# A macaron decoder block on eight cores: far-half squares summed in PSUM, another order of GpSimd's weight splits and of the gated inputs, and scores whose two heads alternate

## The edit

- The far half's first square goes to PSUM (bank 6), and six of its seven sums are written there; only the last goes to `acc2` in SBUF. Before, all sums were in SBUF.
- GpSimd multiplies the gates of pairs 0 and 1 first, then waits until all eight low parts of the far half are written, then splits six units (q0 to q3, k0, k1), the gate of pair 2, k2 and k3, the gate of pair 3, and the v units. Before, it split q0 and q1 ahead of the gate of pair 1.
- ScalarE applies the sigmoid of pair 1 ahead of q0 and q1, and the sigmoids of pairs 2 and 3 between the k units.
- VectorE does all low parts of the far half, then the linear unit of pair 1, then all seven sums of squares, then the taps. Before, the linear unit of pair 1 came after 20 taps of pair 0. The later steps between the taps get other places.
- The scores of a pair of heads: the two heads lie in partitions 0 to 63 and 64 to 127. Before, all six matmuls of one head came before those of the other; now each matmul of the first head is followed by that of the second, into another bank.

```diff
+        far_total = ps[:, 6, 64:64 + HALF]
@@ add_squares
-                if d == 1:
+                if ph == "proj" and t == 1:
+                    eng.wait_ge(m["acc"], 7 * t + d - 1)
+                    eng.tensor_tensor(total if d == DT - 1 else far_total, far_total, square[d % 4], ALU.add).then_inc(m["acc"], 1)
+                elif d == 1:
@@ GpSimd
             sigmoid_scaled(0)
-            lo_part(U_Q)
-            lo_part(U_Q + 1)
             sigmoid_scaled(1)
-            for n in range(U_Q + 2, U_V):
+
+            pool.wait_ge(norms["proj"]["lo1"], 8)
+            for n in range(U_Q, U_Q + 6):
                 lo_part(n)
             sigmoid_scaled(2)
+            lo_part(U_Q + 6)
+            lo_part(U_Q + 7)
+            sigmoid_scaled(3)
             lo_part(U_V)
-            sigmoid_scaled(3)
@@ ScalarE
-                nc.scalar.activation(squares[ph][d % 4], h[:, d, th(t)], ACT.Square).then_inc(m["sq"], 1)
+                out_square = far_total if ph == "proj" and t == 1 and d == 0 else squares[ph][d % 4]
+                nc.scalar.activation(out_square, h[:, d, th(t)], ACT.Square).then_inc(m["sq"], 1)
...
+            sigmoid(1)
             hi_part(U_Q)
             hi_part(U_Q + 1)
-            sigmoid(1)
             for d in range(4, DT):
                 square("proj", 1, d)
...
-            for n in range(U_K, U_V):
-                hi_part(n)
+            hi_part(U_K)
+            hi_part(U_K + 1)
             sigmoid(2)
+            hi_part(U_K + 2)
+            hi_part(U_K + 3)
+            sigmoid(3)
             hi_part(U_V)
-            sigmoid(3)
@@ VectorE
-            between = {(0, 20): lambda: linear_unit(1), (1, 8): lambda: conv_gate(2),
-                       (1, 24): lambda: linear_unit(2), (2, 2): lambda: conv_gate(3), (2, 14): lambda: linear_unit(3),
-                       (2, 22): lambda: inverse("proj", 1), (3, 4): query_sums, (3, 14): query_norm, (3, 22): lambda: key_sums(0)}
+            between = {(0, 26): lambda: conv_gate(2), (1, 4): lambda: conv_gate(3), (1, 14): lambda: linear_unit(2),
+                       (2, 4): lambda: linear_unit(3), (2, 8): lambda: inverse("proj", 1), (2, 20): query_sums, (3, 2): query_norm,
+                       (3, 20): lambda: key_sums(0)}
...
-            add_squares(dve, "proj", 1, range(1, 4))
             for d in range(4, DT):
                 norm_lo("proj", 1, d)
-            add_squares(dve, "proj", 1, range(4, DT))
+            linear_unit(1)
+            add_squares(dve, "proj", 1)
@@ TensorE
-            def score(n):
-                p, rows = n // 2, slice(DH * (n % 2), DH * (n % 2) + DH)
+            def scores(p):
                 pe.wait_ge(qs["lo"], 1)
                 pe.wait_ge(ks["lo"], KT)
-                if n == 1:
+                if p == 0:
                     pe.wait_ge(v_lo, 2)
-                if n >= 2:
-                    pe.wait_ge(s_masked, n - 1)
+                else:
+                    pe.wait_ge(s_masked, 2 * p)
                 for c in range(0, KEYS, 512):
                     w = min(512, KEYS - c)
-                    mm = three(ps[:, score_bank(n) + c // 512, 0:w], qh[rows, p, :], ql[rows, p, :], kh[rows, p, c:c + w], kl[rows, p, c:c + w],
-                               True, True)
-                mm.then_inc(s_done, 1)
+                    for i, (q, k) in enumerate(((qh, kh), (qh, kl), (ql, kh))):
+                        for e in range(2):
+                            rows = slice(DH * e, DH * e + DH)
+                            mm = nc.tensor.matmul(ps[:, score_bank(2 * p + e) + c // 512, 0:w], q[rows, p, :], k[rows, p, c:c + w],
+                                                  start=i == 0, stop=i == 2)
+                            if c + w == KEYS and i == 2:
+                                mm.then_inc(s_done, 1)
```

More of the change, by code:

```diff
@@ L1925, in _ @@
             v_tile(2)
[L1926 to L1931, removed]
+            scores(0)
+            v_tile(3)
+            scores(1)
+            v_tile(4)
+            scores(2)
             v_tile(5, range(4))
-            score(6)
-            score(7)
+            scores(3)
             v_tile(5, range(4, DT))
```

## The program it belongs to

```python
h = h + 0.5 * _swiglu(_rms(h, ffn1_norm[l]), ...)          # first feed-forward
u = _rms(h, mix_norm[l]) @ w_in[l]                         # phase "proj": sums of squares, then one projection
q, k, v, ca, cg = jnp.split(u, ...)                        # 512 columns each
q = _rms(q.reshape(B, S, 8, 64), q_norm[l])                # 8 heads of 64
k = _rms(k.reshape(B, S, 8, 64), k_norm[l])
attn = ...  # three dilated windows over keys, softmax, times v
glu = ca * jax.nn.sigmoid(cg)                              # Conformer half
y = causal depthwise conv of glu, 31 taps; + conv_b; layernorm; silu
h = h + concat([attn, conv]) @ w_out[l]
h = h + 0.5 * _swiglu(_rms(h, ffn2_norm[l]), ...)          # second feed-forward
```

## Baseline

| | before |
|---|---|
| median of 3 runs | 744.33 us |
| profiled execution: time; span of the core shown | 741.49 us; 739.7 us |
| busy: TensorE, VectorE, ScalarE, GpSimd | 96%, 84%, 45%, 7% |
| chain that ended last, by engine | PE 78%, DVE 12%, DMA 6%, issue 2% |
| 500 to 510 us: PE busy, granted clock | 10.00 us, 1.00 |
| 510 to 520 us: PE busy, granted clock | 1.51 us, 0.70 |
| 520 to 530 us: PE busy, granted clock | 8.70 us, 0.79 |
| 530 to 540 us: PE busy, granted clock | 10.00 us, 1.00 |
| 660 to 720 us: share of DMA busy | 0.99 to 1.01 |

### Profiler output for the unedited kernel

One profiled execution on the slowest core, in us unless ns is written; L12 is line 12 of the kernel. 1 busy time (PEld: TensorE's weight loads), 2 busy tenths in 40 slices (PEclk: granted clock), 3 DMA queues, 4 the chain that ended last, 5 costly groups with the idle time before them and its releaser, 6 DMA issues.

```text
span 739.7 us, 10995 instructions; the slowest of 8 cores (737.8 to 739.7 us)
## 1 busy us (share of the span) xinstructions
PE 709.9 (96%) x4175; PEld 670.3 (91%) x4175; DVE 618.9 (84%) x1060; ACT 336.2 (45%) x484; POOL 51.8 (7%) x32
## 2 busy tenths in 40 slices
PE   5899999999999999999999999996899999999997
PEld 5899999999999999999999999996788878788876
DVE  4989898979899797979889797889996559899884
ACT  5863333323323333323323333483232738888772
POOL 0020000000000000000000000006640500000000
PEclk9999999999999999999999999998899999999999
DMA  8422021222312221222302132335340326989991
GB/s 236 140 103 72 29 86 58 87 84 87 86 38 84 79 86 58 86 86 86 86 30 86 59 99 86 113 115 171 116 133 1 103 97 191 332 259 333 340 320 47
DMA packets 32468, 88.52 MB, mean 120 GB/s; under 512 B 3616, under 2 KB 5920, under 8 KB 32416
## 3 DMA queue, kind: packets, MB, share of 16 engines
q1 hardware_dynamic: 32272, 87.46, 37.2%
q10 hardware_dynamic: 144, 0.36, 0.1%
HBM read 87.28 MB, written 0.52 MB: 119 GB/s over the span
## 4 chain that ended last, share of the span: by engine, by line
PE 78%; DVE 12%; DMA 6%; issue 2%; ACT 1%; SPq 1%; POOL 0%; DVEq 0%; ACTq 0%; POOLq 0%
PE ps L1635 26%; PE ps L1637 25%; PE ps L1636 25%; DMA ahead<-in_stream 4%; DVE wl L1103 3%; DVE acc L579 2%; DMA h<-in_xT 1%; DVE xl L1103 1%; DVE xl L1122 1%; PE ps L1945 1%; DVE ps L1487 1%; DVE h L1174 0%; DVE acc L576 0%; DVE kl L1103 0%; ACT wh L739 0%
## 5 line engine op out<-in xcount | busy, mean ns | idle before, releaser
L1635 PE MATMUL ps<-xoh,bh 128*128 128x352 f32 x604 | 196.5, 325 | 9.1 <-DVE xol L1122 9.1
L1637 PE MATMUL ps<-xoh,bl 128*128 128x352 f32 x604 | 195.0, 323 | 0.0
L1636 PE MATMUL ps<-xol,bh 128*128 128x352 f32 x604 | 194.8, 322 | 0.0
L1635 PE MATMUL ps<-kh,bh 128*128 128x352 f32 x376 | 121.5, 323 | 1.6 <-DVE h L1174 1.3
L1635 PEld LDWEIGHTS ps<-xoh,bh 128*128 128x128 f32 x604 | 114.3, 189 | 9.1 <-issue 9.1
L1636 PE MATMUL ps<-kl,bh 128*128 128x352 f32 x376 | 121.1, 322 | 0.0
L1637 PE MATMUL ps<-kh,bl 128*128 128x352 f32 x376 | 120.8, 321 | 0.0
L1636 PEld LDWEIGHTS ps<-xol,bh 128*128 128x128 f32 x604 | 114.5, 190 | 0.0
L1637 PEld LDWEIGHTS ps<-xoh,bl 128*128 128x128 f32 x604 | 114.4, 189 | 0.0
L1174 DVE SCALAR_TENSOR_TENSOR h<-ps,h 128x352 f32<-128x352 f32 x176 | 84.5, 516 | 15.9 <-PE ps L1637 15.9
L1635 PEld LDWEIGHTS ps<-kh,bh 128*128 128x128 f32 x376 | 70.6, 188 | 3.0 <-issue 1.8
(11 more groups left out here) (249 smaller groups left out, 1300.0 us busy)
## 6 DMA issues: line engine op xcount, KB each, us to landing
wraw<-in_stream SPq DMA_DIRECT2D x48, 512.0 KB, 5.7
br<-in_stream SPq DMA_DIRECT2D x69, 256.0 KB, 4.2
h<-in_stream SPq DMA_DIRECT2D x26, 512.0 KB, 10.9
br<-in_stream SPq DMA_DIRECT2D x24, 512.0 KB, 3.4
ahead<-in_stream SPq DMA_DIRECT2D x12, 512.0 KB, 10.2
a<-in_stream SPq DMA_DIRECT2D x19, 256.0 KB, 4.4
tmp<-in_stream SPq DMA_DIRECT2D x6, 512.0 KB, 8.2
h<-in_xT SPq DMA_DIRECT2D x8, 352.0 KB, 8.9
```

The lines of the kernel that those rows point to most:

```text
L1635: nc.tensor.matmul(o, lhs_hi, rhs_hi, start=start, stop=False)
L1636: nc.tensor.matmul(o, lhs_hi, rhs_lo, start=False, stop=False)
L1637: return nc.tensor.matmul(o, lhs_lo, rhs_hi, start=False, stop=stop)
```

## Forecast, written ahead of the run

The prediction took TensorE to bound the kernel nearly everywhere, with the change acting where it does not. From 744.3 us it took 9.2 for the earlier k tiles and 2.6 for the scores: 732.5 us, range 729.5 to 737.

## On the chip

Change in run time: -1.4%.

The changed kernel takes 734.06 us (median of 4 runs, 733.6 to 734.44) against 744.35 us (median of 4, 743.65 to 744.9) on the same chip: 10.3 us less. The ratio is 0.9863, with a 95% interval of 0.9849 to 0.9877. The forecast was 732.5 us, range 729.5 to 737.

What follows compares the result with a forecast made beforehand.

Steps and rivals of the forecast that it cites:

- The wait for the linear unit: Before pair 3's linear tile: TensorE's 9.79 us wait for VectorE's linear unit of pair 1 goes, unit near 503.5 us.
- The new limit: At the k tiles: GpSimd ends k3 near 523 us, about 2 us of waiting left, 9.2 us gained instead of more.
- the taps start near 507 us: VectorE's taps begin near 507 us instead of 515.59 and do not hold TensorE up later.
- the sums as the slow work: On VectorE: one sum of squares took 2.73 us while GpSimd split weights; with a PSUM operand about 0.5 us.
- The scores: Scores of a pair of heads: 1.78 us becomes about 1.1 side by side, 0.65 us less for each of four pairs, 2.6 us.
- A loss of 9.1 us from exposed weight loads: In the scores: each alternating head exposes a weight load of 0.19 us, 48 times, 9.1 us more.
- the slower outcome: GpSimd needs 3 us a unit, leaving 4.4 us gain, and exposed weight loads add 9.1 us: 749 us; chance of slower 0.03.
- The missed step: TensorE's low clock after the 9.79 us stop is avoided, about 1.3 us; no low clock was priced behind the new wait.
- the second feed-forward moves with TensorE: Second feed-forward, DMA nearly full: its loads start once TensorE turns the probabilities, so it moves with TensorE.

## Afterwards

### Why the prediction was right, and by which steps

Main cause of the measured 10.3 us: TensorE's idle time where the column tiles pass into the q and k tiles fell from 9.8 to 2.1 us, which is 7.7 us, and the scores of the four pairs of heads became 2.3 us shorter. The two make 10.0 us. The low clock behind that idle time cost nearly as much after as before (medians of the cores: 1.7 and 2.0 us).

**The wait for the linear unit was the right thing to price.** The forecast said that TensorE's 9.8 us wait for the linear unit of pair 1 would go once VectorE did this unit ahead of the sums and the taps. It did: the unit ran at 503.4 instead of 520.8 us, and the wait is in none of the eight cores any more.

**The new limit was seen and its size was right.** The forecast said that GpSimd, held until the far half's low parts are written, would end the last k unit near 523 us, and that TensorE would stand about 2 us. It ended at 523.15, and TensorE stood 2.1 us. The k tiles start 9.6 us earlier (medians 532.1 and 522.5), where the forecast had 9.2. It had the taps start near 507 us, and they started at 508.0, which held nothing up.

**The order is worth something by itself; the sums in PSUM and the held GpSimd only together.** With the new order and the alternating scores alone the ratio to the kernel before is 0.992; with the scores alone it is 0.9969. The order by itself is thus worth about 0.49%, 3.6 us, give or take 1.6 by the two intervals: TensorE no longer waits 9.8 us for the linear unit, but 5.4 us for GpSimd and 0.9 us for the residual's copy (9.8 - 6.3 = 3.5). On top of the order, sums in PSUM without holding GpSimd give 0.9915, and holding GpSimd with sums in SBUF gives 0.9926: neither is worth anything that can be measured (0.9906 to 0.9934 without both), though TensorE's waits shrink a little, to 5.2 and 6.1 us. Both together give 0.9863, 4.2 us more, and the wait falls from 6.3 to 2.1 us, again 4.2. The reason is one and the same: an operation of VectorE that reads two operands from SBUF does not run beside a GpSimd split, and whichever of them still meets GpSimd is held up. Held back alone, GpSimd meets the sums (2.59 us for one instead of 0.53). Sums in PSUM alone leave the low parts to meet it (6.34 us for four instead of 2.06). Either way ScalarE's squares and its high part of the third q unit come late, GpSimd stands idle for them (2.6 and 5.0 us), and TensorE waits 5.4 or 5.1 us for its last k unit. The same was seen in the kernel before with only the sums moved to PSUM: the sums were quick, the low parts took 7.26 us, and the kernel gained 1.4 us.

The Trainium skill, "SBUF — State Buffer", section "SBUF: two separate sides", says this: the port pair that VectorE and GpSimd share is an exclusive lock, held for a whole instruction, for a VectorE operation with two SBUF inputs against a GpSimd one that reads SBUF. The traces agree: in the kernel before, the first sum ran from 503.12 to 505.85 us, 2.73 us instead of 0.53, and ended 0.4 us after GpSimd's two units, which began at 499.46 and ended at 505.47. In the changed kernel, sums with an operand in PSUM kept 0.53 us under a GpSimd that was busy without a gap.

```profile
499.46 6.01 POOL L688 TENSOR_TENSOR wl<-wraw,wh 128x1024 fp32r<-128x1024 f32 x2 [1.66 <-ACT wh L739]
```

**The forecast had no need of that interaction, as it priced the whole change, but its picture of the parts would have failed.** It named the sums as the slow work. The same reasoning, applied to the sums in PSUM alone before that run, gave 6 to 7 us; the run gave 1.4. That this did not show in the total is partly luck: the change holds GpSimd back as well, for which the reasoning about the sums gave no need.

**The scores were mis-sized by little.** The forecast took 0.65 us off each pair, 2.6 us in all, if the two heads run side by side. They do: 1.21 us a pair instead of 1.78, 0.57 off, 2.3 us, and the run with this part alone gained 0.31%, 2.3 us. No run has the rest of the change without it, so that the two gains add is read from the traces. The Trainium skill, "TensorEngine Tiling (Array Packing)", section "Key Properties", says that different tiles of the array can load weights and multiply in parallel; the pair of 512-column matmuls that fills 0.51 us together, where one alone took 0.49, agrees. A loss of 9.1 us from exposed weight loads, the slower outcome that the forecast allowed for, did not appear. The sum for that outcome was also off by a little: eight GpSimd units at 3 instead of 2.34 us take 5.3 us, which leaves 3.9 us of the 9.2 and not 4.4.

**The missed step is the clock.** The forecast booked 1.3 us as regained, since TensorE would no longer stop for 9.8 us, and put the low clock behind the 2 us stop that it foresaw at nothing. The first half was right: in the kernel before, matmuls of 286 columns started 0.24 us apart instead of 0.13 for 2.9 us behind the stop, which is 1.4 us on that core and 2.0 in the median of the eight. But six of eight cores dropped from 2.4 to 1.2 GHz at the shorter stop as well. Five of them had a granted clock of 0.83 over 10 us, which costs 1.7 us (0.17 of 10). On the worst, 14 matmuls started 0.43 us apart instead of 0.23, which costs about 2.8 us; two cores, with the same stop, stayed at 2.4 GHz.

Stage by stage, in medians of the eight cores, the k tiles start 9.6 us earlier (forecast 9.2), the low clock behind the stop takes 1.7 back (forecast nothing), and the scores give 2.3 (forecast 2.6). That is 10.2 us, against 10.3 measured and 11.8 forecast: the missed term is about the size of the 1.6 us by which the kernel is slower than the forecast (734.06 against 732.5). How much it costs the slowest core is less sharp. Over four runs, cores with a granted clock of 1.000 over the span took 729.6 us on average and those with 0.995 took 732.0, but one at 1.000 also took 731.0.

With the last k unit split by VectorE the stop fell to 0.9 us and the kernel took 731.2 us where the ratio of the changed kernel gives 733.4; the intervals of the two ratios just touch, and five of eight cores still ran at 1.2 GHz for a while, so how much of it is the stop and how much the clock stays open.

**Downstream, the gain passed whole by the medians, and in part by the traces.** The forecast said that the second feed-forward moves with TensorE although its DMA is full. The first transpose of the probabilities came 10.4 us earlier (median of the cores), as much as the kernel gained. In the profiled executions the part behind that point was 1.8 us longer (129.2 against 127.4 us, medians), and TensorE waited 3.0 to 4.1 us in it for the low parts of the second feed-forward's gated inputs, 1.6 to 2.9 before. In the other runs the same part took 127.5 to 128.7 us with a start 1.6 to 12 us earlier, so it isn't settled whether the change costs anything there or this execution did.

### What to carry to other kernels

When an operation of VectorE looks slow, compare it with its quick twin and see what GpSimd did at that moment: if it is a meeting of two engines, making one victim immune only hands the delay to the next, so list all of VectorE's operations with two SBUF operands in that stretch and clear them all, by moving an operand to PSUM and by holding GpSimd back. A start that is held back can end earlier: GpSimd held for some 3 us ended its eight units about 3 us sooner than when it was free. Where TensorE is to stop for even 1 to 2 us behind such narrow matmuls as the ten of one column here, price half-rate matmuls behind the stop, and take the worst of all cores.

### What the runs showed of the hardware

- A stop of 2.1 us, the same on all eight cores of one execution, left the granted clock from 520 to 530 us at 1.00 on two cores, 0.83 on five and 0.66 on one. With a stop of 0.9 us at the same place (the last k unit split by VectorE), five of eight still had 0.83, and on core 0 the drop came some 1.2 us after TensorE had started again. Ahead of both stops stood ten one-column matmuls. With the new order and the scores alone, TensorE also stopped 0.9 us near 514 us, behind matmuls of 286 columns, and there all eight cores kept 1.00 from 510 to 520 us.
- The delay between VectorE and GpSimd goes both ways: GpSimd's units took 3.0 us each while they met VectorE's low parts, and 2.38 us beside VectorE's work with PSUM operands.
- Two matmuls of 64 rows in different halves of the array and different PSUM banks run side by side in fp32r: two of 512 columns fill 0.51 us, one alone 0.49, and six such pairs (three of 512 and three of 192 columns) take 1.21 us.
